# The front of a hybrid GLA, convolution and FFN layer rebuilt: order of x tiles, modulation slabs and small inputs

### Which function is being tuned?

```python
mx = jax.nn.silu(c) @ w_mod[i] + b_mod[i]            # (2048) x (2048, 6 * 2048), also for c_ctx
sh1, sc1, gt1, sh2, sc2, gt2 = [t[:, None, :] for t in jnp.split(mx, 6, axis=-1)]
...
hx = modulate(rmsnorm(x, norm1_g[i]), sh1, sc1)      # h * (1 + scale) + shift
q, k, v, g, lf, lb, cb, cc, cx = split_proj(hx @ w_in[i])
o_x, _, _ = gla_bidir(qh, kh, vh, la_f, la_b, s_f, s_b)
mix = mix_output(o_x, g, cb, cc, cx, conv_grid, conv_w[i], gla_norm_g[i], w_out[i])
x_next = x + gt1 * mix
h2 = modulate(rmsnorm(x_next, norm2_g[i]), sh2, sc2)
x_next = x_next + gt2 * swiglu(h2, w_ffn_gate[i], w_ffn_up[i], w_ffn_down[i])
```

### What was edited?

The ten small inputs that came in separate transfers (identity and triangles, selectors, c and the norm weights, biases, flags, masks) are packed into one 128 x 1006 f32 transfer; the bf16 identity is copied from it, and the GLA norm weight comes later. All eight halo tiles are turned before quarter 0, with modulation slabs 4 and 0 taken between them. The two modulation slabs of quarter n+1 are taken inside quarter n, the first after 18 of its 24 groups, the second after the last. The shift of the first half of the core's own tiles is split in two parts inside quarter 3. The later modulation slabs move: 16 and 17 to 19 each one job earlier, 12 and 13 ahead of the convolution, and five of the others spread between its 8 slabs, the last behind the second output projection slab.

```diff
+PACK = 5 * 128 + 128 + 128 + 96 + 8 + 4 + 2
...
     jobs.append(("q", 0, win[0], KC, 512))
+    mod(16)
     jobs.append(("k", 0, win[1], KC, 512))
-    mod(16)
-    for kind, c0, mods in (("v", 2, (17, 18)), ("g", 4, (19, 12))):
+    mod(17)
+    for kind, c0, mods in (("v", 2, (18, 19)), ("g", 4, (12, 13))):
         for s in range(2):
             jobs.append((kind, s, win[c0 + s], KC, 512))
             mod(mods[s])
-    rest = [13, 14, 15, 8, 9, 10, 11]
+    behind = {0: 8, 2: 9, 4: 10, 5: 14, 6: 11}
     for ch in range(8):
         jobs.append(("conv", ch, t["w_conv"][ch], KC, 384))
-        if rest:
-            mod(rest.pop(0))
+        if ch in behind:
+            mod(behind[ch])
     for n in range(4):
         jobs.append(("outproj", n, t["w_out"][n], KC, 512))
+        if n == 1:
+            mod(15)
...
     if kind == "halo":
-        if n == 0:
-            steps += [("norm", 2), ("norm", 3), ("turn", 2), ("turn", 3), ("shift", 0)]
-            for j in range(4):
-                steps += [("group", (0, j)), ("norm", 4 + j), ("group", (1, j)), ("group", (2, j)), ("turn", 4 + j)]
-            steps.append(("shift", 1))
-            steps += [("group", (s, j)) for j in range(4, NH) for s in range(3)]
-        elif n < 3:
-            steps += [("shift", 0), ("shift", 1)] + [("group", (s, j)) for j in range(NH) for s in range(3)]
+        groups = [("group", (s, j)) for j in range(NH) for s in range(3)]
+        if n < 3:
+            m, m2 = FIRST[2 * n + 2:2 * n + 4]
+            if n == 0:
+                steps += [("norm", 0), ("norm", 1), ("turn", 0), ("norm", 2), ("turn", 1), ("mod", 4), ("norm", 3), ("cols", 4)]
+                for x in range(4, NH):
+                    steps += [("turn", x - 2), ("norm", x)]
+                steps += [("mod", 0), ("turn", 6), ("cols", 0), ("turn", 7)]
+            steps += [("shift", 0), ("shift", 1)] + groups[:18]
+            steps += [("mod", m), groups[18], ("cols", m)] + groups[19:] + [("mod", m2), ("cols", m2)]
         else:
             steps += [("shift", 0), ("shift", 1), ("low", 0), ("low", 1)]
             for u in range(NH):
@@ -150,7 +156,9 @@
                 if u:
                     steps.append(("turn", NH + u - 1))
                 steps.append(("far", u))
-            steps += [("state", "f"), ("turn", NH + NT - 1), ("own", 0), ("own", 1)]
+                if u in (5, 6):
+                    steps.append(("own", u - 5))
+            steps += [("state", "f"), ("turn", NH + NT - 1), ("own", 2)]
...
+    pack = alloc("pack_sb", [128, PACK], F32)
+    consts = pack[:, 0:640].rearrange("p (a i) -> p a i", a=5)
+    sel, rows = pack[:, 640:768], pack[:, 768:896]
+    bmT = pack[:, 896:992].rearrange("p (n j) -> p n j", j=4)
+    mask, flags, pick = pack[:, 992:1000], pack[:, 1000:1004], pack[:, 1004:1006]
...
-            def mod(n, slab):
+            def mod(n):
+                slab, landed = slab_of(MOD_AT[n])
+                pe.wait_ge(slab_in[MOD_AT[n] % NSLAB], landed)
                 ps = bank("mod", n)
                 for i in range(4):
                     for j in range(4):
                         ins = pe.matmul(ps[32 * j:32 * j + 32, :], lhsT=scT[:, 4 * i + j, :], rhs=slab[:, 4 * i + j, :], start=(i == 0), stop=(i == 3))
                 ins.then_inc(P.sem, P.tick("mod", n))
+                P.known[("job", MOD_AT[n])] = P.n
...
-            pe.wait_ge(small, 16 * 4)
-            for name, rows, n in (("c", rows_c, 32), ("g", rows_g, 32), ("w", rows_w, 24)):
-                ps = bank("rows", name)
-                pe.matmul(ps[:, 0:n], lhsT=rows[0:n, :], rhs=consts[0:n, 0, 0:n], start=True, stop=True).then_inc(P.sem, P.tick("rows", name))
+            pe.wait_ge(pack_in, 16)
+            ps = bank("rows")
+            pe.matmul(ps[:, 0:128], lhsT=rows, rhs=consts[:, 0, :], start=True, stop=True).then_inc(P.sem, P.tick("rows"))
             pe.wait_ge(V.sem, V.at("scT"))
             for i, (kind, n, _, nk, cols) in enumerate(JOBS):
                 slab, landed = slab_of(i)
@@ -538,18 +537,10 @@
                     pe.wait_ge(V.sem, V.at("os"))
                     low_rank(0, 0)
                     halo_state("b")
-                pe.wait_ge(slab_in[i % NSLAB], landed)
-                if kind == "mod":
-                    mod(n, slab)
-                    P.known[("job", i)] = P.n
-                    if n == FIRST[0]:
-                        pe.wait_ge(small2, 16 * 6)
-                    if n == FIRST[1]:
-                        pe.wait_ge(ident_in, 16)
-                        for x in range(2):
-                            transposes(("x", x), xn[x % 2], None, None)
-                    if n < 8:
-                        mod_columns(n)
+                if kind not in ("mod", "halo"):
+                    pe.wait_ge(slab_in[i % NSLAB], landed)
+                if kind == "mod" and n >= 8:
+                    mod(n)
                 elif kind == "halo":
                     for what, at in walk(kind, n):
                         if what == "group":
@@ -559,7 +550,13 @@
                                 ins = pe.matmul(ps[:], lhsT=hxh[:, 4 * n + k, j * 128:(j + 1) * 128], rhs=slab[:, k, s * 512:(s + 1) * 512], start=(k == 0), stop=(k == 3))
                             ins.then_inc(P.sem, P.tick(kind, n, s, j))
                             P.known[("job", i)] = P.n
+                        elif what == "mod":
+                            mod(at)
+                        elif what == "cols":
+                            mod_columns(at)
                         elif what == "shift":
+                            if at == 0:
+                                pe.wait_ge(slab_in[i % NSLAB], landed)
                             pe.wait_ge(*((A.sem, A.at("hs", n)) if at else (V.sem, V.at("hs", n))))
...
-                if kind == "mod" and n == FIRST[1]:
-                    for x in range(2):
-                        first_norm(x)
-                    for x in range(2):
-                        turn(x)
-                elif kind == "halo":
+                if kind == "halo":
                     for what, at in walk(kind, n):
                         if what == "group" and by_act(n, *at):
                             copy((kind, n, *at), so_far(*at), B.of(kind, n, *at)[:])
@@ -840,7 +831,7 @@
                             A.known[("hs", n)] = A.n
                         elif what == "low" and at == 0:
                             copy(("l", 1, 0), laug[0:32, T:T + 512], B.of("l", 1, 0)[0:32, :])
-                        elif what == "own" and at == 1:
+                        elif what == "own" and at == 2:
...
+            dve.wait_ge(pack_in, 16)
+            dve.tensor_copy(out=identb[:], in_=consts[:, 0, :]).then_inc(V.sem, V.tick())
...
-                if kind == "mod":
+                if kind == "mod" and n >= 8:
                     mod_row(n)
                     before = n
-                if kind == "mod" and n < 8:
-                    if n == FIRST[1]:
-                        for x in range(2):
-                            first_norm(x)
-                        for x in range(2):
-                            turn(x)
-                    mod_columns(n)
-                    if n < 4:
-                        scales(n)
                 elif kind == "halo":
                     for what, at in walk(kind, n):
+                        if what == "mod":
+                            mod_row(at)
+                            before = at
+                        elif what == "cols":
+                            mod_columns(at)
+                            if at < 4:
+                                scales(at)
...
-                        elif what == "own" and at == 0:
+                        elif what == "own" and at < 2:
                             dve.wait_ge(A.sem, A.at("x", NH + 3, "col"))
                             dve.wait_ge(V.sem, V.at("x", NH + 3, "col"))
-                            shift_scale(lambda k: own_half(k, 0), range(KC), 0)
+                            shift_scale(lambda k: own_half(k, 0), range(8 * at, 8 * at + 8), 0)
...
-            pool.dma_start(out=identb[:], in_=consts_d[:, 0, :]).then_inc(ident_in, 16)
...
-            for dst, src in ((rows_c[:], c2_d), (consts[:], consts_d), (rows_g[:], ng_d), (rows_w[:], cw_d)):
-                sp.dma_start(out=dst, in_=src).then_inc(small, 16)
-            for dst, src in ((pick[:], pick_d), (bmT[:].rearrange("p n j -> p (n j)"), bmodT), (flags[:], flags_d), (mask[:], mask_d), (sel[:], sel_d),
-                             (glagb[:], glag_d.partition_broadcast(128))):
-                sp.dma_start(out=dst, in_=src).then_inc(small2, 16)
+            sp.dma_start(out=pack[:], in_=pack_d).then_inc(pack_in, 16)
             for x in range(NH + NT):
                 if x == NH:
                     sp.wait_ge(P.sem, P.at("mod", FIRST[7]))
                 load_xt(x)
             for i, (kind, n, _, nk, cols) in enumerate(JOBS):
+                if kind == "q":
```

(43 more changed lines are left out.)

### Where does the old version spend its time?

One profiled execution on the slowest core, in us unless ns is written; L12 is line 12 of the kernel. 1 busy time (PEld: TensorE's weight loads), 2 busy tenths in 40 slices (PEclk: granted clock), 3 DMA queues, 4 the chain that ended last, 5 costly groups with the idle time before them and its releaser, 6 DMA issues.

```text
span 1786.6 us, 21581 instructions; the slowest of 8 cores (1768.4 to 1786.6 us)
## 1 busy us (share of the span) xinstructions
PE 1610.0 (90%) x7989; PEld 755.8 (42%) x8114; DVE 547.5 (31%) x925; ACT 351.6 (20%) x694; POOL 277.0 (16%) x252
## 2 busy tenths in 40 slices
PE   1557698998999978998999999999999999999996
PEld 0323244444445433444444444444444444444442
DVE  1335372188245532225211122100221110220047
ACT  1530174166233210123200000011001000001124
POOL 1000000000000000234000054000252000450036
PEclk9978799999999998999999999999999999999998
DMA  9959962475676899542578345342344532345423
GB/s 173 233 86 149 182 185 48 83 126 104 125 130 124 139 183 207 133 87 48 116 144 146 67 77 110 73 95 42 65 85 93 95 68 51 71 94 95 80 74 154
DMA packets 51530, 198.30 MB, mean 111 GB/s; under 512 B 3436, under 2 KB 3812, under 8 KB 47972
## 3 DMA queue, kind: packets, MB, share of 16 engines
q0 software_dynamic: 44096, 159.59, 50.7%
q1 hardware_dynamic: 7332, 37.33, 5.9%
HBM read 348.10 MB, written 8.39 MB: 200 GB/s over the span
## 4 chain that ended last, share of the span: by engine, by line
PE 81%; DMA 8%; DVE 5%; issue 3%; ACT 2%; another core or an unknown queue 1%; POOL 0%; SPq 0%; DVEq 0%; POOLq 0%; ACTq 0%
PE psf L402 54%; PE psf L666 14%; PE psf L559 4%; DMA slab<-w_kv 3%; DMA xt<-xs 3%; PE psf L656 3%; DMA slab<-w_conv 2%; PE psf L636 1%; PE psf L396 1%; PE psf L461 1%; ACT junkbc L682 1%; DVE kf L1051 1%; DVE xn L922 1%; PE psf L419 0%
## 5 line engine op out<-in xcount | busy, mean ns | idle before, releaser
L402 PE MATMUL psf<-h2T,slab 128*128 128x512 bf16 x2634 | 579.0, 379 | 2.8
L402 PEld LDWEIGHTS psf<-h2T,slab 128*128 128x128 bf16 x2688 | 262.7, 98 | 319.2 <-issue 4.0
L1305 POOL TENSOR_TENSOR xres<-xres,etmp 128x512 f32<-128x512 f32 x160 | 212.8, 1335 | 242.4 <-DVE etmp L1151 242.4
L666 PE MATMUL psf<-slab,hT 128*128 128x512 bf16 x1128 | 247.9, 379 | 1.3
L402 PE MATMUL psf<-hxT,slab 128*128 128x512 bf16 x1024 | 234.1, 389 | 16.1 <-DMA slab<-w_conv 16.1
L1279 DVE TENSOR_TENSOR hT<-psf,sgate 128x512 bf16<-128x512 f32 x88 | 60.9, 692 | 481.3 <-PE psf L402 481.3
L908 ACT ACTIVATE sgate<-psf 128x512 bf16<-128x512 f32 x88 | 52.5, 597 | 779.9 <-PE psf L402 761.2
L1151 DVE TENSOR_TENSOR etmp<-psf,bc 128x512 f32<-128x512 f32 x160 | 110.0, 691 | 276.9 <-PE psf L666 180.5
L666 PEld LDWEIGHTS psf<-slab,hT 128*128 128x128 bf16 x1152 | 112.7, 98 | 135.9
L402 PEld LDWEIGHTS psf<-hxT,slab 128*128 128x128 bf16 x1024 | 101.2, 100 | 142.1 <-issue 32.7
L559 PE MATMUL psf<-slab,hxh 128*128 128x512 bf16 x373 | 92.9, 410 | 28.7 <-DMA slab<-w_kv 20.2
(11 more groups left out here) (192 smaller groups left out, 1065.2 us busy)
## 6 DMA issues: line engine op xcount, KB each, us to landing
slab<-w_mod POOLq DMA_DIRECT2D x24, 2048.0 KB, 17.0
slab<-w_ffn_gate POOLq DMA_DIRECT2D x11, 2048.0 KB, 12.8
slab<-w_ffn_up POOLq DMA_DIRECT2D x11, 2048.0 KB, 12.8
slab<-w_ffn_down POOLq DMA_DIRECT2D x12, 1536.0 KB, 10.6
xt<-xs SPq DMA_DIRECT2D x16, 1024.0 KB, 12.7
slab<-w_in POOLq DMA_DIRECT2D x6, 2048.0 KB, 27.3
slab<-w_conv POOLq DMA_DIRECT2D x8, 1536.0 KB, 22.9
xres<-xs SPq DMA_DIRECT2D x8, 1024.0 KB, 19.6
```

Source lines behind the costliest of these rows:

```text
L402: ins = pe.matmul(ps, lhsT=lhs(k), rhs=rhs(k), start=(k == 0), stop=(k == KC - 1))
L666: ins = pe.matmul(ps[:], lhsT=hT[:, c, t * 128:(t + 1) * 128], rhs=slab[:, c, :], start=(c == 0), stop=(c == nk - 1))
L1305: pool.tensor_tensor(out=x, in0=x, in1=etmp[added[0] % 2][:], op=ALU.add).then_inc(G.sem, G.tick("res", added[0]))
```

### How fast was the old version?

| | us |
|---|---|
| time before, median of 3 runs | 1785.17 (1783.84 to 1788.21) |
| the profiled execution's own time | 1788.22 |
| its span on the slowest core (core 2) | 1786.6 |
| spans of the 8 cores | 1768.4 to 1786.6 |
| PE busy / PEld / DVE / ACT / POOL | 1610.0 / 755.8 / 547.5 / 351.6 / 277.0 |
| granted TensorE clock of the cores | 0.965 to 0.972 |
| share of the chain of waits: PE / DMA / DVE / issue / ACT | 81% / 8% / 5% / 3% / 2% |

### Did it help?

The kernel now needs 1.1% less time.

The changed kernel took 1767.1 us (median of four runs) against 1785.39 us, a ratio of 0.9891 with a 95% interval of 0.9871 to 0.9911. One of the four runs, at 2007.4 us, was slow with a lower clock on one die, and the ratios go by fast runs alone (the other three have a median of 1766.0 us). Its slowest core (core 6) has a span of 1766.6 us, the cores 1744.1 to 1766.6 us.

What follows compares the result with a forecast made beforehand. Until about 270 us the front was taken as bound by transfers and the x-tile chain, not TensorE. Terms 4 - 6 + 6 + 12 gave 16 us won, 1769 us, range 1755 to 1784.

Steps and rivals of the forecast that it cites:

- The first quarter: 4 us forecast: Quarter 0 of the halo projection: with all eight tiles turned first, it ends near 108 us instead of 112.2, 4 us won.
- the start of the quarter at 83 us: Quarter 0 starts near 83 us, once the needed transfers have landed and the two shifts are done.
- 72 to 80 us for 14 to 16 MB: Ahead of quarter 0: landing time of slabs, x and small inputs, at 7.8 MB in 45 us, then 232 GB/s.
- 7 us behind them: Ahead of quarter 0: time for the two shifts after the transfers, which TensorE had awaited for 3.2 and 4.5 us.
- may bring x tiles earlier: Front of the kernel: the single packed input may bring x tiles earlier; no size given.
- The gap ahead of each quarter stays: Before each quarter: the next k/v load still starts when the last group ends, so the gap (112.2 to 129.5 us) stays.
- A modulation slab inside each quarter: 6 us lost forecast: Slab and columns formerly hidden in the gap now run inside the quarter: 2 us lost, three times, 6 us.
- its quarter 0 of 25 us (83 to 108): Quarter 0 after the change: starts near 83 and ends near 108 us.
- Own tiles shifted inside quarter 3: 6 us forecast: Shifting own tokens inside quarter 3 takes away the 6.3 us wait on DVE, counted as 6 us won.
- The spread of the later modulation slabs: 12 us forecast: Convolution: spreading later slabs removes most of the 9.1 and 7.0 us waits for conv slabs, counted as 12 us won.
- The rival of 1792 us: In-quarter modulation slab not landed, TensorE waits, k/v loads slip about 5 us each, quarter 0 starts at 95; slower: chance 0.09.

### Why the predicted time was right, and which of its terms were not

**Main cause.** Most of the gain of 18 us (1785.39 to 1767.1 us, ratio 0.9891) is made by the end of the first quarter (quarter 0) of the halo projection, which comes at 96.7 instead of 112.2 us, 15.5 us sooner. It takes two parts of the change together. The small inputs in one transfer let the first x tile be normalised at 11.3 us instead of 39.3, and the new order uses these tiles at once, so that all eight are turned when the quarter starts and it runs in 25.7 us, where it took 42.7 with stops for tiles 4 to 7. With the inputs in ten transfers again the quarter ended at 114.2 us, and the kernel took 1782.6 us, ratio 1.0011 (0.9975 to 1.0048). With the old tile order and the packed input the quarter ended at 111.2 us, and the kernel took 1777.5 us.

**The first quarter: 4 us forecast, 15.5 measured.** The forecast took quarter 0 to be held back by what must land before it. The step that failed was the start of the quarter at 83 us: 72 to 80 us for 14 to 16 MB at the transfer rates of the kernel before, and 7 us behind them. It began at 71 us. The last x tile and the second modulation slab were in at 58 us, and the k/v slab at 68 us, 4 to 12 us sooner than the forecast had it; the last shift was over 3 us behind that, and not 7. The rate was not a constant: in the first 45 us it rose from 174 to 228 GB/s at the same busy share, because fewer small packets stood among the large ones; with the inputs in ten transfers again it was back at 177. The sentence that the packed input "may bring x tiles earlier" had the decisive mechanism, with no number. In the trace before, the software queue and the hardware queue moved 989 packets each between 8 and 38 us, in the trace after 651 each, and on every core of both the two counts lie within 3% of each other. With the old order and the packed input, where the x queue had nothing to send for part of that time, they were 824 and 470. So while both had work, the two alternated packet by packet, and a small packet used up a turn beside a large one of the weights. In this way 0.6 MB of small inputs in ten transfers held the x tiles back by 28 us. The Trainium skill, "DMA: Bandwidth & Descriptors", section "Queues, rings and completion order", states that each engine goes round its queues one packet at a time. The equal counts of this case agree with it.

**The gap ahead of each quarter stays.** Right: 17.3 us before, 15.3 after, in front of quarter 1, and 52.9 and 52.2 us for the three gaps together. In both kernels GpSimd issues the next k/v load only when the last group of the quarter has ended (97.3 us after, behind a quarter that ended at 96.7).

**A modulation slab inside each quarter: 6 us lost forecast, about 10 measured.** With the two modulation slabs taken behind the quarter again the kernel took 1756.0 us (10 us less by the ratios, 0.9835 to 0.9891), and quarter 3 began at 190.4 instead of 200.3 us. Of these 10 us, 7.5 are the work itself (three times 2.5 us that had been hidden in the gap), a bit more than forecast. The remaining 2.4 us are shorter gaps, which the forecast did not have; there the second modulation slab's load is issued 4.0 us behind the k/v slab's, in the changed kernel 1.5 us behind it. That this is why was not tested. The forecast also counted 2 us twice: its quarter 0 of 25 us (83 to 108) is already 2 us longer than the 23.2 us of the matmuls, and the 6 us hold them again.

**Own tiles shifted inside quarter 3: 6 us forecast.** The wait of 6.3 us on VectorE went, and the stretch from the start of quarter 3 to q, the first projection of the core's own tokens, went from 74.3 to 67.9 us. With the shift put back at the end the wait returned and the stretch was 73.7 us, 6.0 us longer on the mean of the eight cores as well, but the kernel's time (1768.3 us) is not apart from the changed one's. The term is right by the traces and not shown by the time.

**The spread of the later modulation slabs: 12 us forecast, about 2 measured.** The waits for the last two conv slabs are 16.4 us after and 16.1 before, and with the old order of slabs the kernel took 1765.7 us with 15.1 us of waits, and from q to the end 2 us more on the mean of the cores (1495.7 and 1493.5 us). The failed step is the reading of what made these slabs late: not the modulation slabs beside them, but the first 6 MB of the residual tiles (x, loaded again for the addition behind the output projection), which SyncE's queue issues from 626 us on. With these held until the last conv slab had begun, the waits were 2.1 us and the kernel took 1744.1 us. By the stretch from q to the output projection (436.0 to 417.9 us on the slowest cores) 18 of these 23 us are due to it.

**The sum.** Forecast 4 - 6 + 6 + 12 = 16 us, measured 18. By the traces of the slowest cores it is 15.5 - 5.1 + 6.4 = 16.8 us up to q (285.0 to 268.2 us). Here -5.1 is the stretch from the end of quarter 0 to the start of quarter 3, 98.5 us before and 103.6 after: quarters 1 and 2 are 5.8 us longer and the gaps 0.7 us shorter. 3.2 us more lie behind q, which makes the 20.0 us between the two spans; on the mean of the eight cores it is 4.5 us, of which the spread of the slabs is about 2 and the rest stays open. So the total was right by luck: a term too small by 11.5 us met one too large by 10. The rival of 1792 us (a modulation slab taken inside a quarter has not landed, and TensorE waits there while it holds the k/v buffer) failed in its first step: these slabs had landed (no wait ahead of them on the slowest core, and at most 1.6 us on any).

### What carries over to other kernels?

Put the many small inputs of a kernel in one wide transfer (or behind the data that the first long chain needs, which no run tried), and let the order of work use the early data at once. Here the packed transfer alone and the new order alone brought at most 1 us to the end of the first quarter, and both together 15.5. Work that is hidden in a wait costs its full length when it is moved out of it: 2.5 us in each of three quarters. When a load is late, look at all queues in that stretch, not just at the neighbours in its own: holding back the large transfer that isn't needed yet was worth 18 us, as much as the whole change. When a run differs from another by more than its edit explains, compare the stretch that the edit touches: here 5 of 23 us came from ahead of it.

### What did the runs show of the hardware?

The rate at which busy DMA engines move data depended on the mix: between 8 and 38 us, 178 GB/s with 617 of 1,978 packets under 512 B, and 243 GB/s with 96 of 1,302. Over the eight cores it was 167 to 209 GB/s before, 238 to 245 after, and 168 to 189 with only the small inputs put back in ten transfers.

TensorE's granted clock fell behind waits. From 640 to 720 us it was 0.87 with two waits of 8 us for slabs, and 0.98 with one wait of 2 us; the first 16 matmuls behind such a wait took 5.74 us instead of 3.63. In the 5.8 us behind the first wait the mean clock was 0.62, a part at the lower level of 1.2 GHz, and in the 17 us after that it was 1.00, all at 2.4 GHz. So a wait of 8 us cost about 10.
